# One encoder step: the input projection in five blocks with its conv taps, C stored by frame, the kept gate columns turned by PE

### Which function is being tuned?

```python
z = rmsnorm(x, p['norm_mix']) @ p['w_in']
za, zg, zq, zk, zv, zc = jnp.split(z, SPLITS, axis=-1)
a = za * jax.nn.sigmoid(zg)
a, conv_new = causal_dwconv(a, conv_past, p['conv_a_w'], p['conv_a_b'])     # 31 taps, 256 channels
o_a = jax.nn.silu(layernorm(a, p['conv_a_ln_g'], p['conv_a_ln_b']))
o_b, k_new, v_new = banded_window_attention(q, k, v, ...)
o_c, re_new, im_new = s5_mixer(zc, ...)                                     # a scan over the frames
mixed = jnp.concatenate([rmsnorm(o_a), rmsnorm(o_b), rmsnorm(o_c)], axis=-1)  # with gains
x = x + mixed @ p['w_out']
gate, ffn_new = causal_dwconv(h @ p['w_gate'], ffn_past, p['ffn_conv_w'], p['ffn_conv_b'])   # h = rmsnorm(x)
x = x + (jax.nn.silu(gate) * (h @ p['w_up'])) @ p['w_down']
```

### Which lines change?

**`project_in` is rewritten and unrolled.** It takes the FFN's five blocks; a product is one piece (8 steps x 3 passes) in one of two banks. The order of tiles is gates, values, C, K, V, Q. Next-block rows are loaded in the third to sixth product of a block, squared on ACT after products 4 to 7, rooted and scaled after product 8; half of their turns run on PE after product 10 and half after product 11. ACT evacuates all products but the values, gates with the sigmoid in the same step, C strided by frame position. DVE gates the values straight from their banks, then runs all 62 taps of that block with the accumulator in PSUM (the last tap writes `Z`), and in block 1 62 more of 32 columns for the sample. Split weights have three buffers. The tap weights and past rows are loaded as rows and turned by PE in place of DMAs of single elements on ACT's queue. The new conv rows are stored here.

**C by frame.** `u` is now `(t s c)`: a position of all chunks is contiguous; `norm_groups` reads C in pieces with a step of 260 elements.

**No taps elsewhere.** `ssm_run` and `attend` have none; `TAPS`, `Conv`, `RowNorm` and `WeightStream` are gone. `ssm_prepare` loses the load of the conv state.

**Attention:** the two halves' value products alternate. **FFN:** the kept columns are stored with f innermost, one PE transpose makes 44 rows of them, ACT copies these, SP stores them contiguously; for block 1 this happens in block 2, for the last block within its last down products.

```diff
+PIN_ORDER = (T_GATE, T_GATE + 1, T_VAL, T_VAL + 1, T_C, T_C + 1, T_K, T_V, T_Q, T_Q + 1, T_Q + 2, T_Q + 3)
+def by_frame(Z, t):
+
+    at = z_at(t)
+    return Z[:, at:at + COLS].rearrange("p (s c) -> p c s", s=L)
...
+            def hi(n):
+                if n >= UN:
+                    return
+                if n >= 3:
+                    act.wait_ge(s_used, n - 2)
+                act.wait_ge(s_raw[n % 2], 32 * (n // 2 + 1))
+                act.activation(w_hi[n % 3][:], w_raw[n % 2][:], ACT.Copy).then_inc(s_hi, 1)
...
+            def evacuate(b, j):
+                n, t = b * MZ + j, PIN_ORDER[j]
+                act.wait_ge(s_used, n + 1)
+                for at, of, cols in parts(b):
+                    src = out_b[n % 2][:, of:of + cols]
+                    if j < 2:
+                        ins = act.activation(gv[:, j, at:at + cols], src, ACT.Sigmoid)
+                    elif t >= T_C:
+                        ins = act.activation(by_frame(Z, t)[:, at // L:(at + cols) // L, :], src.rearrange("p (c s) -> p c s", s=L), ACT.Copy)
+                    else:
+                        z = z_at(t) + at
+                        ins = act.activation(Z[:, z:z + cols], src, ACT.Copy)
+                ins.then_inc(s_sig if j < 2 else s_ev, 1)
...
+            for b in range(NB):
+                more = b + 1 < NB
+                for j in range(MZ):
+                    if more and j == MZ - 1:
+                        for k in range(4):
+                            x_split(b + 1, k)
+                    if j not in (2, 3):
+                        evacuate(b, j)
+                    hi(b * MZ + j + 3)
+                    if more:
+                        if 4 <= j < 4 + RT[b + 1]:
+                            rows_squared(b + 1, j - 4)
+                        if j == 8:
+                            rows_root(b + 1)
+                            for t in range(RT[b + 1]):
+                                rows_scaled(b + 1, t)
...
+                if more:
+                    for k in range(4, KD):
+                        x_split(b + 1, k)
...
+            def conv(b, i):
+
+                k, t = i // 2, i % 2
+                at, n, _ = FBLK[b]
+                done = (2 * CONV_W) * (b + (b > 1)) + i
+                tap(t, k, at, n, acc_b[t][:, 0:n], Z[:, t * AW + at:t * AW + at + n], done)
...
+            def tap(t, k, at, n, acc, to, done):
+
+                x, c = Z[:, t * AW + at + k:t * AW + at + k + n], cw[:, t * CONV_W + k:t * CONV_W + k + 1]
+                if k:
+                    dve.wait_ge(s_acc, done - 1)
+                if k == 0:
+                    dve.tensor_scalar(acc, x, c, cb[:, t:t + 1], ALU.mult, ALU.add).then_inc(s_acc, 1)
+                else:
+                    last = k == CONV_W - 1
+                    dve.scalar_tensor_tensor(out=to if last else acc, in0=x, scalar=c, in1=acc, op0=ALU.mult, op1=ALU.add).then_inc(s_acc, 1)
...
+            def product(b, j):
+                n, nb = b * MZ + j, width(b)
+                pe.wait_ge(s_lo, n + 1)
...
+                for k in range(KD):
+                    if j == 0:
+                        pe.wait_ge(s_xlo, KD * b + k + 1)
+                    ins = three_passes(pe, out_b[n % 2][:, 0:nb], w_hi[n % 3][:, k, :], w_lo[n % 3][:, k, :], x_hi[:, k, 0:nb], x_lo[:, k, 0:nb],
+                                       k == 0, k == KD - 1)
+                    if j == MZ - 1 and k < KD - 1:
+                        ins.then_inc(s_free, 1)
+                ins.then_inc(s_used, 1)
...
+            for b in range(NB):
+                more = b + 1 < NB
+                for j in range(MZ):
+                    product(b, j)
+                    if more and j == MZ - 2:
+                        for k in range(4):
+                            turn(b + 1, k)
...
+                if more:
+                    for k in range(4, KD):
+                        turn(b + 1, k)
...
-        u = Z[:, U:U + 2 * COLS].rearrange("p (t c s) -> p t c s", t=2, s=L)
+        u = Z[:, U:U + 2 * COLS].rearrange("p (t s c) -> p t c s", t=2, s=L)
...
-            conv = Conv(Z, S, s_tap, 0, CONV_BEGUN, OW - CONV_BEGUN)
-            conv.first(dve)
-
-            conv.taps(dve, 1, TAPS[0])
             dve.wait_ge(s_e, 1)
             dve.wait_ge(s_mev, 4 * 4)
...
+                halves = [(slice(kv * HD, (kv + 1) * HD), slice(kv * 2 * np_, (kv + 1) * 2 * np_)) for kv in range(2)]
+                for rows, cols in halves:
+                    pe.matmul(ob[s][rows, 0:2 * np_], vs[s][:, rows], pt1[s][:, cols], start=True, stop=False)
+                for rows, cols in halves:
+                    ins = pe.matmul(ob[s][rows, 0:2 * np_], vs[s][0:rest, P + rows.start:P + rows.stop], pt2[s][0:rest, cols],
                                     start=False, stop=True)
...
+            if t >= T_C:
+                return by_frame(Z, t)[:, c * (PC // L):(c + 1) * (PC // L), :]
+            at = (t * AW if t < T_A else z_at(T_B) + (t - T_B) * COLS) + c * PC
             return Z[:, at:at + PC]
+
+        def same_form(a, t):
+
+            return a.rearrange("p (c s) -> p c s", s=L) if t >= T_C else a
...
-            def keep_left(b):
-
-                act.wait_ge(s_conv, (b + 1) * NF)
-                s = 0 if b > 1 else 1
-                for t in range(HALO):
-                    act.dma_start(out[("new_ffn_conv_p", "new_ffn_conv_s")[s]][t, :].rearrange("(f p) -> p f", p=P), left[:, :, s, t],
-                                  allow_slow_non_contiguous=True).then_inc(s_left, 16)
+            def keep_left(i):
+
+                act.wait_ge(s_left, i + 1)
+                act.activation(left_rows[i][:], turn_b[1][0:HALO * NF, 0:P], ACT.Copy).then_inc(s_left_row, 1)
...
-                if b == 1 or not more:
-                    keep_left(b)
...
                         after(n_dn(b, 2, o))
+                        if o == 4:
+                            keep_left(1)
...
+            def keep_left(i):
+
+                pe.wait_ge(s_conv, ((2, NB)[i]) * NF)
+                pe.transpose(turn_b[1][0:HALO * NF, 0:P], left[:, 1 - i, :, :].rearrange("p t f -> p (t f)"), ident[:]).then_inc(s_left, 1)
```

539 lines of the change are left out of this document (234 added, 305 removed).

### What does the profiler show before the change?

How to read it: one execution, slowest core, us unless ns; L and a number is a source line. 1 busy time by engine, 2 the same in 40 slices (tenths; PEclk the granted TensorE clock), 3 DMA queues, 4 the chain that set the end, 5 groups by cost and what they waited for, 6 DMA issues and landing times.

```text
span 2762.1 us, 36172 instructions
## 1 busy us (share of the span) xinstructions
PE 2478.7 (90%) x13445; PEld 2201.1 (80%) x13445; DVE 1161.0 (42%) x1999; ACT 970.0 (35%) x1605; POOL 1188.0 (43%) x616
## 2 busy tenths in 40 slices
PE   5888764688899669999999989999999999999996
PEld 5888752334555369999999988999999999999996
DVE  1297797915895643322433223322233231232221
ACT  4332312014555334333433323433334232343431
POOL 2333249001452035555545535444545444555552
PEclk9999986888999789999999999999999999999998
DMA  4333220020002445444543374533335433344446
GB/s 91 101 100 82 79 43 6 0 1 15 0 0 24 147 115 150 129 122 121 155 148 111 115 84 132 160 107 101 113 94 162 130 103 105 112 124 139 125 125 75
DMA packets 543308, 265.52 MB, mean 96 GB/s; under 512 B 113318, under 2 KB 536906, under 8 KB 543178
## 3 DMA queue, kind: packets, MB, share of 16 engines
q1 hardware_dynamic: 523610, 263.69, 34.9%
q10 hardware_dynamic: 19568, 0.08, 1.3%
HBM read 246.36 MB, written 17.43 MB: 96 GB/s over the span
## 4 chain that ended last, share of the span: by engine, by line
PE 62%; DMA 2%; DVE 1%; SPq 0%; POOL 0%; ACT 0%; issue 0%; ACTq 0%
PE ffn_bank L142 20%; PE ffn_bank L143 20%; PE ffn_bank L144 20%; DMA ffn_w_raw<-in_w_out 1%; DMA ffn_w_raw<-in_w_down 1%; PE ffn_bank L2356 1%; PE ffn_bank L2269 0%; POOL ffn_w_lo L1969 0%; DVE ffn_xm_lo L2102 0%; SPq L1884 0%; ACT ffn_w_hi L1978 0%; PE ffn_bank L2290 0%; DVE ffn_xT L2114 0%; DVE ffn_bank L2135 0%; DVE ffn_yrow L2185 0%
## 5 line engine op out<-in xcount | busy, mean ns | idle before, releaser
L1969 POOL TENSOR_TENSOR ffn_w_lo<-ffn_w_raw,ffn_w_hi 128x1024 fp32r<-128x1024 f32 (+1 forms) x380 | 888.8, 2341 | 897.6 <-ACT ffn_w_hi L1978 897.5
L142 PE MATMUL ffn_bank<-ffn_xf_hi,ffn_w_hi 128*128 128x386 f32 (+5 forms) x1760 | 625.7, 356 | 5.7 <-DVE ffn_xf_lo L2166 5.7
L143 PE MATMUL ffn_bank<-ffn_xf_lo,ffn_w_hi 128*128 128x386 f32 (+5 forms) x1760 | 622.9, 354 | 0.0
L144 PE MATMUL ffn_bank<-ffn_xf_hi,ffn_w_lo 128*128 128x386 f32 (+5 forms) x1760 | 621.7, 353 | 0.0
L1978 ACT ACTIVATE ffn_w_hi<-ffn_w_raw 128x1024 fp32r<-128x1024 f32 (+1 forms) x380 | 391.6, 1033 | 624.7 <-PE ffn_bank L144 343.0
L142 PEld LDWEIGHTS ffn_bank<-ffn_xf_hi,ffn_w_hi 128*128 128x128 f32 x1760 | 331.6, 188 | 20.8 <-issue 6.3
L143 PEld LDWEIGHTS ffn_bank<-ffn_xf_lo,ffn_w_hi 128*128 128x128 f32 x1760 | 332.7, 189 | 12.4
L144 PEld LDWEIGHTS ffn_bank<-ffn_xf_hi,ffn_w_lo 128*128 128x128 f32 x1760 | 332.3, 189 | 12.2
L142 PE MATMUL ffn_bank<-ffn_h_hi,ffn_w_hi 128*128 128x384 f32 (+2 forms) x880 | 312.5, 355 | 21.0 <-POOL ffn_w_lo L1969 17.4
L144 PE MATMUL ffn_bank<-ffn_h_hi,ffn_w_lo 128*128 128x384 f32 (+2 forms) x880 | 310.5, 353 | 0.0
L143 PE MATMUL ffn_bank<-ffn_h_lo,ffn_w_hi 128*128 128x384 f32 (+2 forms) x880 | 310.1, 352 | 0.0
(11 more groups left out here) (346 smaller groups left out, 3488.2 us busy)
## 6 DMA issues: line engine op xcount, KB each, us to landing
ffn_w_raw<-in_w_gate SPq DMA_DIRECT2D x220, 256.0 KB, 3.3
ffn_w_raw<-in_w_up SPq DMA_DIRECT2D x220, 256.0 KB, 3.2
ffn_w_raw<-in_w_down SPq DMA_DIRECT2D x160, 256.0 KB, 3.3
pin_w_raw<-in_w_in SPq DMA_DIRECT2D x96, 256.0 KB, 3.2
ffn_w_raw<-in_w_out SPq DMA_DIRECT2D x160, 128.0 KB, 2.8
ffn_w_raw<-in_w_down SPq DMA_DIRECT2D x80, 192.0 KB, 2.7
mixed<-z_t SPq DMA_DIRECT2D x40, 208.0 KB, 3.1
pin_x<-in_x_prompt SPq DMA_DIRECT2D x4, 2048.0 KB
```

Of the source, the lines that this page charges most:

```text
L142: pe.matmul(out, w_hi, x_hi, start=first, stop=False)
L143: pe.matmul(out, w_hi, x_lo, start=False, stop=False)
L144: return pe.matmul(out, w_lo, x_hi, start=False, stop=last)
L1969: pool.tensor_tensor(w_lo[n % 3][:, 0:c], w_raw[n % 2][:, 0:c], w_hi[n % 3][:, 0:c].bitcast(F32), ALU.subtract).then_inc(s_lo, 1)
```

### How long did it take before?

| | us |
|---|---|
| three timed runs | 2754.12, 2757.32, 2764.69 |
| median | 2757.32 |
| the profiled execution | 2763.85 |
| its span, first to last instruction | 2762.1 |
| `project_in` | 0 to 398.2 |
| `ssm_prepare` | 398.2 to 462.1 |
| `ssm_run` | 462.1 to 633.5 |
| `attend` | 633.5 to 869 |
| `norm_groups` | 869 to 959.8 |
| `out_and_ffn` | 959.8 to 2762.1 |

### Faster or slower?

Faster: a run takes 5.9% less time than it did.

The kernel after takes **2596.85 us** in the median of four runs (2594.93 to 2599.93), the kernel before 2758.53 in four runs beside them. The ratio is 0.9413 with a 95% interval of 0.9393 to 0.9434. Forecast were 2610, in a range of 2570 to 2692. The profiled run of after took 2597.43 us, its span is 2595.4.

What follows compares the result with a forecast made beforehand. PE was busy for 231.1 of the projection's last 278.2 us, and DVE alone set two parts of the scan. Terms -70 - 51 + 4 - 30 = -147 took the median 2757.32 to 2610 us, range 2570 to 2692.

Steps and rivals of the forecast that it cites:

- Projection: Input projection: ends at 328 us in place of 398.2, a gain of 70 (bounds 50 and 85).
- the rest: Projection: its time besides the matmuls, 122 us before, where the gain lies since products gain nothing.
- As if begun at 28: Projection's start: first product, done in step with the splits, ends near 32.5 us, equal to a start at 28.
- Rival C: Projection: block borders stay, PE standing some 10 us more at each; +40, 2650 us; chance 0.10.
- The free rate: DVE's taps in the projection: unstopped by POOL with the accumulator in PSUM, 0.51 to 0.675 us each.
- Rival A: Projection: POOL stops PSUM taps too, DVE becomes the bound; loss of 11 for a gain of 70, 2691; chance 0.10.
- Scan: Scan: -51 us (bounds 18 and 58), -33 from DVE's earlier start and -18 from 72 contiguous passes.
- Norms: Norms: reading C in steps of 1040 bytes slows ten ACT squares and ten DVE scalings; +4 us.
- nearer to the exposed end: Norms: of hidden 0 and all exposed 7 us, +4 was taken, as PE waits for each square.
- Attention: Attention: alternating value products gain 0 (bounds -5 and +3), as DVE, busy 186.8 of 235.5 us, keeps its work.
- FFN: FFN: replacing two scattered history stores that hold up weight loads gives -30 us (bounds 25 and 39).
- rival E: Projection: weights come one after another, 8.0 us a unit were only one under way; +187, 2797 us; chance 0.04.

Runs made afterwards that it cites:

- d3: Kernel after with the next block's rows squared, scaled, turned and split only after the twelfth product: 2652.02 us, ratio 0.9601 to before.
- d1: Kernel after with the taps' accumulator in SBUF in place of PSUM: 2663.19 us, ratio 0.964 to before.
- d2: Kernel after with 58 of each block's 62 taps on 8 columns only: 2595.37 us, ratio 0.9395 to before.
- c1_after: Kernel after, unchanged, rerun as yardstick on the chip of the c and e runs: 2605.43 us, ratio 0.9417 to before.
- e2: Kernel before with only the new storing of the FFN's kept gate columns: 2733.61 us, ratio 0.988 to before.
- c2: Kernel after with C stored in the order of the sequence again: 2626.31 us, ratio 0.9488 to before.
- c3: Kernel after with attention's value products one half after the other again: 2611.63 us, ratio 0.9441 to before.
- d4: Kernel after with the scan's final states turned by PE and stored as rows: 2595.53 us, ratio 0.9396 to before.
- c4: Kernel after with the FFN's kept columns stored as before, in 4-byte elements from ACT's queue: 2639.09 us, ratio 0.9535 to before.
- e1_faster: Kernel after with earlier x splits, spread scan loads, two table doublings on DVE, final states stored as rows: 2574.68 us, ratio 0.9307 to before.

### Why the prediction held, and where it did not

**Projection (-70 forecast, -76 measured).** The mechanism is as told: the gain lies in what stood around the products. The first product begins 9.4 us earlier (28.24 for 37.62), and four borders of 15.2 us in all stand in place of three of 58.2. Twelve waits of PE for DVE's copies, 8.9 us in before, are gone; the prediction has them in its 122 us of "the rest" and doesn't name them. "As if begun at 28" was 28.24, partly by luck: 28 stood for a product in step with the splits, while the product waits for none of them and its first 14 passes lie 0.32 us apart, at the lower clock, for which 2 us were given and which cost 2.3. The products are a little cheaper than worked out: passes of 384, 416 and 448 columns start 0.173, 0.188 and 0.203 us apart, 271 us in all and not 275. The borders cost some 14 us more than passes in their place would, where 18 were given. The tail was 6.1 for 5. Rival C has its answer in d3, which has the waits that C feared; after has none.

**DVE's cover.** The free rate held: 0.528 us a tap at 384 columns (16.89 / 32) for the 0.51 worked out, and 32 taps of 448 columns in

```profile
163.99 19.02 DVE L401 SCALAR_TENSOR_TENSOR pin_bank<-z_t,conv_cw,pin_bank 128x448 f32<-128x448 f32 x32
```

0.594 for 0.59. The reading of the earlier trace rows, no stop among 110 operations with a PSUM operand, was the right one: none of after's 348 taps takes over 0.686 us. d1 shows what a stop would have done, d2 that the taps set nothing. Rival A was priced at 364 + 45 = 409 and was 389.9 in d1: its price has each of the 60 remainders stop DVE, and in d1 26 taps are stopped.

**Scan (-51, -49.2).** DVE's start was put at 25 us and is 26.8 (25.6 in c1_after); the state products bind it, as forecast, and POOL's table, done at 404.71 + 4.54 = 409.25, does not:

```profile
404.71 4.54 POOL L834 TENSOR_TENSOR s_e<-s_e,srun_g_re 128x2048 f32<-128x2048 f32 x1
...
412.98 2.29 DVE L881 TENSOR_TENSOR s_bs<-srun_m_re,s_e 128x2048 f32<-128x2048 f32 x1 [35.98 <-ACT srun_m_im L854]
```

The strided gathers were worth 6.5 (7.9 forecast), the passes behind the chain 16.6 (18). What the step did not have is PE's stop, 1.1 us in after and up to 8.6 in others; e2 shows it with the scan of before, too.

**Norms (+4, and 0.6 by c2).** The price of one strided read was about right, taken from ACT's strided write: 2.9 us more on ACT for 3.5, 3.1 on DVE for about as much. It came from two unlike operations, a copy and a GELU; c2 and after show that one GELU differs as much. The estimate from the page of the Trainium skill (Vector Engine (DVE) Microarchitecture Reference, Measured stream behaviour on trn2), 2.8 us on DVE, agrees with the 3.1. The step that failed is "nearer to the exposed end": by c2 nearly all of it is hidden. The 0.6 is within what this stage differs by without any cause that is known, and the +2.2 between the two traces is no measure of it: the stage is 88.2 to 92.1 us in traces that share this code.

**Attention (0 forecast, -12.3 measured): the step that failed.** It reasoned that DVE is busy for 186.8 of 235.5 us and keeps its work. That is true, and did not exclude a gain, since the rest of the stage is time in which DVE waits. Two things lie in the 12.3, and they are told apart by splitting the stage at the first maximum of the loop of steps. The loop is 175.5 us in before (694.5 to 870.0), 175.3 in e2 and 175.4 in c3, which all have serial products; it is 169.3 in after, 170.8 in c1_after and 170.7 in d4. So the alternation gives 4.6 us (c3 against c1_after) to 6.2 (before against after). Most of it lies at the loop's end: from DVE's last maximum to the end of the stage there are 14.2 us in before and c3, 10.0 in after and 10.1 in c1_after. Two of DVE's waits for PE show why, before, then in c3:

```profile
DVE att_vs L1407 <- PE att_bank L1529: 1.6, 1, 1.6
DVE att_vs L1404 <- PE att_bank L1529: 1.6, 1, 1.6
```

```profile
739.50 0.23 DVE L1351 TENSOR_SCALAR att_vs<-att_v_odd 128x128 f32<-128x128 f32 x1 [1.61 <-PE att_bank L1473]
```

They stand in the last steps, behind PE's value products, and are 0.4 and 0.5 us in after and c1_after. Behind DVE's last operation the stage goes on for 3.9 us in before and c3 and 2.0 in after and c1_after. In the steps ahead of them DVE's waits for scores come to 3.6 us in before and 4.0 in both c1_after and c3: there the step's reasoning holds nearly, and it fails where the loop runs out and nothing is left on DVE to cover PE. The Trainium skill (TensorE: Matmul & The Clock Gate, Part 3: Packing small matmuls — row/col tiling) has products on different column groups run at the same time; the two halves write rows 0 to 63 and 64 to 127, and the rows of c1_after agree: eight products in 1.2 us, and 2.3 in c3, where the halves follow one another. The prediction asked neither what the edit does to PE nor whether PE was ever waited for.

The other 6 us lie ahead of the loop, and the kernel before, too, can run without them. Head of `attend` in before, then in e2, which has the same attention:

```profile
633.80:694.40 60.60, 53.36 (x162) 27.25 (x163) 30.35 (x47) 25.72 (x68) 10.39 (x19) 0.86 0.08 17
```

```profile
640.50:695.70 55.20, 48.18 (x163) 24.25 (x163) 30.57 (x47) 25.72 (x68) 10.40 (x19) 0.97 0.09 19
```

The same PE instructions take 60.6 us at a mean granted clock of 0.86 and 55.2 at 0.97; after has 54.6 at 1.00, c1_after 56.0 at 0.97. So no part of the change is needed for the shorter head. The profiled run of before spent part of this stretch at the lower of PE's two levels, e2's hardly any. Ahead of it PE had been busy for 68.68 of 70.9 us in before, and in e2 for 69.37 of 79.5 with a stop of 7.67; what made the clock fall in the one and not in the other stays open, and so does how often before has the longer head.

**FFN (-30, -31.4).** Confirmed from both sides by c4 (+33.9) and e2 (-31.5). The waits for remainders are 27.2 us of the 31.5 and 25.9 of the 33.9, so 4 to 8 us come on top of them, where 4 were put down to the slower clock; whether the clock makes all of them no run tells.

**Weights one after another** (rival E) didn't come: in after, PE has no wait for a remainder in the projection. d1 has one of 5.1 us.

### What carries over to other kernels?

Price an edit on every engine that it touches, and ask of each whether anything in that stage waited for it: "the busiest engine keeps its work" gives no zero as long as that engine waits for the one that gets faster, if only where a loop runs out. The largest gain came from work that was moved and not removed (turns and scalings one block ahead, taps beside products), and it held because the accumulator lies in PSUM, where DVE was not stopped by GpSimd here. Stores of single elements cost the transfers around them more than themselves; a transpose, a copy and a store of rows replaced them here at a price too small to be seen in these traces.

### What did the runs show of the hardware that was not expected?

PE stops in the middle of the scan, waiting for no semaphore. In c1_after SP issues eight stores of the last states from 450.01 us on, 2 KB each, which make 4224 packets of 4 bytes between 451.3 and 469.8 us; PE stands from 459.96 to 467.15 and once more for 1.0. Stops in all: 1.1 us in after, 8.2 to 8.6 in c1 to c4, 0.5 at most in d1 to d3, which have the same stores. The kernel before has it as well: e2, whose scan is that of before, shows

```profile
578.39 0.67 PE L1014 MATMUL srun_bank<-srun_g_re,s_cd 128*32 128x260 f32 x2 [7.67 <-issue]
```

and a scan of 179.9 us, where the profiled run of before has no such gap and 171.7. All four c runs and e2 have the long stop, with the stores of elements; e1_faster, which ran on the same chip as they, stores rows and has none (scan 119.3). That is a link with the stores, by one trace without them, which carries three other edits, against five with them; and the stores alone don't make the stop, as after, d1 to d3 and the profiled run of before show.

The expectation of d4 had PE's instructions queue behind the small packets. The times of the packets speak against it in that form. In c1_after the only load of instructions near the stop runs from 455.86 to 457.37, and is over 2.6 us before the stop begins; during the stop there are packets of stores alone, and they go on for 2.6 us after PE does. In e2 the load begins at 580.75, when PE has been running again since 578.39. And after, d1, d2 and d3, in which the load takes 6.2 to 7.0 us amid the stores, have the short stop or none. What holds PE stays open.
